# The feed-forward norm of a two-layer transformer: unscaled x transposed, gains in the high and low parts, the token's factor behind the products

**Trace summary.** The page is one execution under the profiler, slowest core; times in us unless marked ns, Lnnn a source line. Parts: engine busy times, 40 slices in busy tenths (PEclk is TensorE's granted clock), DMA queues, the critical chain, the costliest instruction groups (busy, mean ns, idle before and its releaser), DMA issues.

```text
span 1987.1 us, 27565 instructions
## 1 busy us (share of the span) xinstructions
PE 1912.1 (96%) x10719; PEld 1655.7 (83%) x10719; DVE 1477.9 (74%) x1251; ACT 1214.2 (61%) x1053; POOL 61.7 (3%) x71
## 2 busy tenths in 40 slices
PE   8998999999999999999899999999999999999997
PEld 8888998878879888998788888887888878888875
DVE  6767577354437857577478888888888888898887
ACT  5554464443334544555377777877777777877774
POOL 1010000000000010000010000000000000000100
PEclk9999999999999999999999999999999999999999
DMA  7456965465514553456489999999999999999995
GB/s 257 149 135 216 317 192 181 159 213 185 184 64 150 169 156 112 127 159 201 160 300 394 359 389 383 364 389 352 394 368 374 386 356 392 362 386 376 367 394 199
DMA packets 241267, 535.07 MB, mean 269 GB/s; under 512 B 10964, under 2 KB 33976, under 8 KB 240808
## 3 DMA queue, kind: packets, MB, share of 16 engines
q1 hardware_dynamic: 232224, 502.31, 71.5%
q10 hardware_dynamic: 5944, 22.82, 3.3%
q0 software_dynamic: 3024, 8.89, 1.8%
HBM read 526.50 MB, written 22.15 MB: 276 GB/s over the span
## 4 chain that ended last, share of the span: by engine, by line
PE 80%; DVE 10%; issue 5%; ACT 3%; DMA 1%; POOL 1%; DVEq 0%; ACTq 0%; POOLq 0%; SPq 0%
PE psum L498 25%; PE psum L500 24%; PE psum L499 24%; PE psum L489 4%; DVE work_r L1439 3%; PE psum L486 3%; DVE work L1439 2%; ACT work_r L1048 2%; ACT work L1045 1%; DMA work<-in_w_gate_exp_dram 1%; POOL pow_out L1016 1%; DVE work L1511 1%; DVE work L1461 0%; DVE inv_part L1439 0%; DVE work L1852 0%
## 5 line engine op out<-in xcount | busy, mean ns | idle before, releaser
L1439 DVE TENSOR_TENSOR work_r<-work,work_r 128x2048 fp32r<-128x2048 f32 (+1 forms) x569 | 1080.5, 1914 | 320.0 <-ACT work_r L1048 318.3
L1048 ACT ACTIVATE work_r<-work 128x2048 fp32r<-128x2048 f32 (+1 forms) x573 | 919.3, 1612 | 354.7 <-PE psum L500 281.1
L498 PE MATMUL psum<-work_r,work_r 128*128 128x512 f32 (+1 forms) x2920 | 1044.8, 358 | 26.6 <-DVE work_r L1439 15.1
L500 PE MATMUL psum<-work_r,work_r 128*128 128x512 f32 (+1 forms) x2920 | 1030.3, 353 | 0.0
L499 PE MATMUL psum<-work_r,work_r 128*128 128x512 f32 (+1 forms) x2920 | 1029.2, 352 | 0.0
L498 PEld LDWEIGHTS psum<-work_r,work_r 128*128 128x128 f32 x2920 | 553.3, 190 | 108.3 <-DVE work_r L1439 21.2
L500 PEld LDWEIGHTS psum<-work_r,work_r 128*128 128x128 f32 x2920 | 552.8, 189 | 76.3
L499 PEld LDWEIGHTS psum<-work_r,work_r 128*128 128x128 f32 x2920 | 553.8, 190 | 70.9
L1048 ACT ACTIVATE work<-psum 128x1024 f32<-128x1024 f32 (+2 forms) x65 | 58.4, 917 | 98.7 <-PE psum L500 42.9
L489 PE MATMUL psum<-const,work 128*128 128x128 f32 x732 | 99.1, 275 | 20.1 <-DVE work L1439 10.0
L1048 ACT ACTIVATE work_r<-psum 128x512 fp32r<-128x512 f32 (+1 forms) x100 | 69.2, 700 | 78.8 <-PE psum L489 65.3
(11 more groups left out here) (138 smaller groups left out, 518.0 us busy)
## 6 DMA issues: line engine op xcount, KB each, us to landing
work<-in_w_gate_exp_dram SPq DMA_DIRECT2D x112, 1024.0 KB, 7.4
work<-in_w_up_exp_dram SPq DMA_DIRECT2D x112, 1024.0 KB, 8.0
work<-in_w_down_exp_dram SPq DMA_DIRECT2D x112, 1024.0 KB, 7.1
work<-in_w_in_dram SPq DMA_DIRECT2D x128, 512.0 KB, 4.5
work<-in_w_gate_dense_dram SPq DMA_DIRECT2D x22, 512.0 KB, 4.0
work<-in_w_up_dense_dram SPq DMA_DIRECT2D x22, 512.0 KB, 5.0
work<-in_w_down_dense_dram SPq DMA_DIRECT2D x11, 1024.0 KB, 5.0
token_rows<-const_dram ACTq DMA_DIRECT2D x3, 3072.0 KB, 16.7
```

What stands on the lines that cost most here:

```text
L498: nc.tensor.matmul(o, a[0], b[0], start=first, stop=False, skip_group_check=not check)
L500: return nc.tensor.matmul(o, a[1], b[0], start=False, stop=last, skip_group_check=not check)
L1048: return nc.scalar.activation(o, i, ACT.Copy)
L1439: return v.tensor_tensor(o, a, b, op)
```

**Timings so far.**

| what | value |
|---|---|
| time, median of 3 runs | 1990.94 us (1987.32 to 1991.64) |
| time of the profiled execution | 1988.74 us |
| its span | 1987.1 us |
| TensorE busy | 1912.1 us, 96% |
| VectorE busy | 1477.9 us, 74% |
| ScalarE busy | 1214.2 us, 61% |
| chain that ended last | TensorE 80%, VectorE 10%, issue 5%, ScalarE 3% |
| granted TensorE clock from 401 to 404, 404 to 407, 407 to 410 and 410 to 414 us | 1.00, 0.58, 0.85, 1.00 of full speed |

**Reference program.**

```python
def rmsnorm(x, g):
    xf = x.astype(jnp.float32)
    y = xf * lax.rsqrt(jnp.mean(xf * xf, axis=-1, keepdims=True) + EPS)
    return (y * g.astype(jnp.float32)).astype(x.dtype)

def swiglu(h, w_gate, w_up, w_down):
    return (jax.nn.silu(h @ w_gate) * (h @ w_up)) @ w_down

for l in range(DEPTH):
    ...                                  # x = x + mixer, x = x + cross attention
    h = rmsnorm(x, norm_ffn[l])
    if l % 2 == 0:
        x = x + swiglu(h, w_gate_dense[l // 2], w_up_dense[l // 2], w_down_dense[l // 2])
    else:                                # router logits from h, softmax over the top 2
        x = x + moe_swiglu(h, w_router[l // 2], w_gate_exp[l // 2], w_up_exp[l // 2], w_down_exp[l // 2])
return rmsnorm(x, norm_final)
```

**Patch.** For the feed-forward norm alone, TensorE transposes x itself as soon as the last sum into x is made. The gain is loaded at the start with one feature per partition, and enters as a per-partition factor of the high and of the low part, in pieces of 128x256. In the dense layer the token's factor enters at SiLU's scale and at the multiplication by the up product. In the expert layer the router's logits carry no token factor; their difference is multiplied by it, and xn is made after the choice of experts. In the list `norm_ffn_T` comes ahead of `norm_ffn`, so squares and power follow the split. The fillers are 8 ahead of the transposes and 16 or 24 behind them, in place of 60 ahead.

```diff
-norm_ffn norm_ffn_T ffn""".split()
+norm_ffn_T norm_ffn ffn""".split()
-        gain = sb("gain", [P, 4 + 96])
+        gain = sb("gain", [P, 4 + 96 + DEPTH * KT])
+        def ffn_gain(layer, kt):
+            at = 4 + 96 + layer * KT + kt
+            return gain[:, at:at + 1]
 # TensorE, norm_T
                 if s == "norm_ffn":
-                    keep_busy(7, 60)
+                    src = x
+                    keep_busy(7, 8)
+                    wait_evacuated(pe, unit_index(layer, "x_o.1"))
...
-                pe.wait_ge(sem("xn_ready"), i + 1)
+                if s != "norm_ffn":
+                    pe.wait_ge(sem("xn_ready"), i + 1)
 # TensorE, ffn: gate_up
+                    if isinstance(g, int) and g == 0:
+                        pe.wait_ge(sem("norm_out"), 2 * 3 + j + 1)
 # TensorE, the first layer's norm_mix_T
-                            pe.wait_ge(sem("rows_in"), 16 * 3)
+                            pe.wait_ge(sem("rows_in"), 16 * 4)
+                            tr(psum[:, 3, SEQ:SEQ + DEPTH * KT], gain_rows[0:DEPTH * KT, 2, 0:P], DEPTH * KT)
 # TensorE, step ffn
-                        pe.wait_ge(sem("norm_out"), 2 * (4 * layer + 4))
                         if layer == 0:
+                            keep_busy(3, 16)
                             ffn(hT, NB, DENSE_GROUPS, 0)
                         else:
+                            keep_busy(3, 24)
+                            pe.wait_ge(sem("norm_out"), 2 * (4 * layer + 4))
 # ScalarE, at the start
+            act.dma_start(gain_rows[0:DEPTH * KT, 2, 0:P], t["norm_ffn"].rearrange("l (k p) -> (l k) p", p=P)) \
+               .then_inc(sem("rows_in"), 16)
 # ScalarE, norm_high
+                    if s == "norm_ffn":
+                        dst = halves(hT_router if layer else hT)[0]
+                        for q in range(4):
+                            kt = 4 * j + q
+                            last = f(dst[:, kt * SEQ:(kt + 1) * SEQ], pb(4 + 2 * j, 2)[:, q * SEQ:(q + 1) * SEQ], ACT.Copy,
+                                     scale=ffn_gain(layer, kt))
+                        last.then_inc(sem("norm_hi"), 1)
 # ScalarE, ffn: group
-                    f(silu_g[par][:, 0:wd].rearrange("p (b n) -> p b n", b=blocks), gate, ACT.Silu) \
-                        .then_inc(sem("silu_ready"), 1)
+                    for b in range(blocks):
+                        last_silu = f(silu_g[par][:, b * FF_UNIT:(b + 1) * FF_UNIT], gate[:, b, :], ACT.Silu,
+                                      scale=pow_out[:, b:b + 1])
+                    last_silu.then_inc(sem("silu_ready"), 1)
 # ScalarE, the order of steps
-                        if s == "norm_ffn" and layer == 0:
-                            for j in range(2):
-                                ffn_first(j)
                     elif s[-2:] == "_T" and s[:-2] in NORM_NO:
+                        if s == "norm_ffn_T" and layer == 0:
+                            ffn_first(0)
                         norm_high(layer, s[:-2])
+                        if s == "norm_ffn_T" and layer == 0:
+                            ffn_first(1)
 # ScalarE, the expert layer, behind the exponential of top_diff
+                            act.wait_ge(sem("xn_ready"), 4 * DEPTH)
+                            act.dma_start(GAIN_ROW, t["norm_final"].partition_broadcast(P)).then_inc(sem("gain_in"), 16)
 # VectorE, norm_low
+                    if s == "norm_ffn":
+                        for q in range(4):
+                            kt = 4 * j + q
+                            cols = slice(kt * SEQ, (kt + 1) * SEQ)
+                            last = v.scalar_tensor_tensor(halves(where)[1][:, cols], pb(4 + 2 * j, 2)[:, q * SEQ:(q + 1) * SEQ],
+                                                          ffn_gain(layer, kt), stored(where[0], where[2])[:, cols],
+                                                          ALU.mult, ALU.subtract)
+                        last.then_inc(sem("norm_out"), 1)
 # VectorE, ffn: group
-                    tt(v3(hid[par][:, 0:wd], blocks), v3(silu_g[par][:, 0:wd], blocks), up, ALU.mult) \
-                        .then_inc(sem("hidden_ready"), 1)
+                    for b in range(blocks):
+                        q = slice(b * FF_UNIT, (b + 1) * FF_UNIT)
+                        last_hid = v.scalar_tensor_tensor(hid[par][:, q], up[:, b, :], pow_out[:, b:b + 1], silu_g[par][:, q],
+                                                          ALU.mult, ALU.mult)
+                    last_hid.then_inc(sem("hidden_ready"), 1)
 # VectorE, the expert layer
-                        tt(top[:, 10, 0:2], tops[:, :, 1], tops[:, :, 0], ALU.subtract).then_inc(sem("top_diff"), 1)
                         tt(top[:, 0, :], top[:, 3, :], top[:, 4, :], ALU.add).then_inc(sem("chosen_ready"), 1)
+                        step(tt(top[:, 10, 0:2], tops[:, :, 1], tops[:, :, 0], ALU.subtract))
+
+                        tt(top[:, 10, 0:2], top[:, 10, 0:2], pow_out[:, 0:NB], ALU.mult).then_inc(sem("top_diff"), 1)
+                        dve.wait_ge(sem("gain_in"), 16 * 4 * DEPTH)
+                        for b in range(NB):
+                            last = v.scalar_tensor_tensor(xn[:, b, :], x[:, b, :], pow_out[:, b:b + 1], GAIN_ROW, ALU.mult, ALU.mult)
+                        last.then_inc(sem("xn_ready"), 1)
```

More of the change, by code:

```diff
@@ L1080, in norm_squares @@
                     wait_evacuated(act, unit_index(layer, "out1" if s == "norm_x" else "x_o.1"))
+                if s == "norm_ffn" and layer == 0:
+                    junk = [tile(4), tile(5)]
                 for b in range(NB):
@@ L1092, in norm_high @@
                     act.wait_ge(sem("norm_transposed"), 2 * i + j + 1)
-                    copy(dst[:, j * 1024:(j + 1) * 1024], pb(4 + 2 * j, 2)).then_inc(sem("norm_hi"), 1)
+                    if s == "norm_ffn":
[5 more added lines that the diff above has]
+                        last.then_inc(sem("norm_hi"), 1)
+                    else:
+                        copy(dst[:, j * 1024:(j + 1) * 1024], pb(4 + 2 * j, 2)).then_inc(sem("norm_hi"), 1)
                 if i == 0:
@@ L1099, in norm_high @@
                 nxt = t["norm_final"] if row == DEPTH else t[name][row]
-                act.wait_ge(sem("xn_ready"), i + 1)
+                if row == DEPTH:
+                    return
+                if s == "norm_ffn":
+                    act.wait_ge(sem("gain_in"), 16 * (i + 1))
+                else:
+                    act.wait_ge(sem("xn_ready"), i + 1)
                 act.dma_start(GAIN_ROW, nxt.partition_broadcast(P)).then_inc(sem("gain_in"), 16)
@@ L1414, in _ @@
                         if layer == 0:
+                            act.wait_ge(sem("pow_out"), POW.index((layer, "norm_ffn")) + 1)
                             ffn(DENSE_GROUPS, 0, NB, [0, 0])
@@ L1472, in norm @@
             def norm(layer, s):
-                norm_scale(layer, s).then_inc(sem("xn_ready"), 1)
+                if s == "norm_ffn":
+                    dve.wait_ge(sem("squares_ready"), 4 * layer + 4)
+                    power(layer, s, ss[:, :], NB, 1.0 / D)
+                    if layer == 0:
+                        v.memset(top[:, 17, 0:1], 0.0).then_inc(sem("xn_ready"), 1)
+                else:
+                    norm_scale(layer, s).then_inc(sem("xn_ready"), 1)
             def norm_low(layer, s):
@@ L1483, in norm_low @@
                     dve.wait_ge(sem("norm_hi"), 2 * i + j + 1)
+                    if s == "norm_ffn":
+                        for q in range(4):
[5 more added lines that the diff above has]
+                        last.then_inc(sem("norm_out"), 1)
+                        continue
                     if where is hT:
@@ L1650, in gains @@
                 v.tensor_copy(gain[:, 4:100], psum[:, 3, P:P + 96])
+                v.tensor_copy(gain[:, 100:100 + DEPTH * KT], psum[:, 3, SEQ:SEQ + DEPTH * KT])
                 v.tensor_copy(gain[:, 2:4], psum[:, 3, 2:4])
```

**Forecast.** TensorE, busy 96% of the span, was taken as bound, its restart set by the serial norm chain. Dense restart 5.6 + expert layer 1.7 + clock 0.9 - start 0.3 = 7.9 us, giving 1983 us, range 1979 to 1987.5.

**Effect.** The edit hardly moved the run time (-0.38%).

| | before | after |
|---|---|---|
| time, median | 1988.29 us (13 runs, 1986.58 to 1993.34) | 1980.81 us (13 runs, 1976.89 to 1985.90) |
| ratio, 95% interval | | 0.9962 (0.9953 to 0.9970) |
| span of the profiled execution | 1987.1 us | 1980.2 us |

A forecast was written before the change was run, and what follows sets the result against it.

The forecast's parts named there:

- The dense restart: Dense layer, last sum into x to first feed-forward product: the product starts after four scaled subtractions, near 397.6; gain 5.6 us.
- Router earlier by 4.4 us: Expert layer: transposes, four copies and eight subtractions let the router start at 988.6 instead of 993.0, a gain of 4.4.
- 1.7 us left of it in the expert layer: Expert layer: scaling of x (2.48 us) moves between choice of experts and selection, with one small multiply; 1.7 us stay.
- 0.9 us back from the clock: Dense restart: TensorE's gap shrinks from 2.6 to about 0.9 us; half of the clock's 1.7 us cost returns, 0.9 us.
- 0.3 us lost at the start: Kernel's start: one more small load, transpose and copy cost up to 0.3 us.
- The way to the other side: Fillers cut from 60 to 8: half clock some 15 us per layer, ending near 1997 us; slower given 0.04.
- The split SiLU and gating: Dense groups: the splits of SiLU and gating hide behind products; no cost was counted.

**Why the prediction was right.**

The main cause, stated outright: the change took the squares, the power, the scaling pass and half of the low part off the path between the last sum into x and the first product of the dense feed-forward, and that path went from 11.59 to 5.92 us. TensorE had only fillers and transposes there, and so this one stretch gives 5.67 us, where the medians differ by 7.5 and the two traces by 6.9. It is not mainly the clock: with fillers in TensorE's waits ahead of the first dense product and of the router, and nothing else changed, the kernel before still took 1987.79 us, and from there to the kernel after with its remaining long wait filled too it is 8.5 us by the ratios.

- **The forecast** was 1983 us, 7.9 us less than the 1990.94 us known then. Measured were 1980.81 against 1988.29 in the same comparison, 7.5 us less. The change of time is what was forecast. The distance of 2.2 us between 1983 and 1980.81 comes from the median before, which more runs lowered by 2.65 us. The sum came out so near partly by luck: of its four terms the first was met by its steps, the second fell short in the trace of the kernel after, and the third was met by other steps than those forecast.
- **The dense restart, 5.6 us forecast, 5.67 measured.** The forecast was that the weights' high part, their low part and four pieces of the norm's low part follow each other, and they did: 1.92 us from the last product on, 2.29 us, and 1.6 us where 1.7 was reckoned. Putting squares and power back in front cost 3.28 us of it, and making the first product wait for both halves cost 1.57 us. The rest, 0.8 us, was not tried by itself. The traces make it out of two parts: without the scaling pass VectorE starts on the weights' low part 1.6 us earlier (5.28 us behind the sum with squares and power in front, against 6.86 in the kernel before), and the norm's low part in eight small pieces takes 0.8 us longer up to the product than in two large ones (5.48 us from the start of the weights' low part to the first product where both halves are waited for, against 4.73).
- **Squares and power put back in front, alone,** took the kernel from 1980.81 to 1987.14 us, but by the distances in the traces only 4.2 of these 6.3 us are the chain in both layers. With fillers in the longer gaps it took 1981.83 us. An undo that lengthens a wait of TensorE measures the wait and what the clock does after it; to read the chain alone the gap has to be bridged.
- **Router earlier by 4.4 us: 4.30 measured.** The eight low pieces took 3.23 us, the router went from 11.59 to 7.29 us behind the sum.
- **1.7 us left of it in the expert layer: 0.50 in the profiled execution of the kernel after, and 2.17 in the runs whose clock held** (25.77 to 23.60). The scaling, 2.47 us between the choice of experts and the selection, gave back 2.1 us where 2.7 was reckoned. The step that missed is the clock at this place: the forecast left out that TensorE now idles 1.81 us ahead of the gather, and that the clock can fall there: the gather took 5.47 us in place of 3.74. With the gap filled or, in two other kernels, by luck, it took 3.84. That the scaling was the price was shown by moving it ahead of the choice of experts, where VectorE waits for the router anyway: the first expert product came another 2.16 us earlier, and the kernel took 1977.11 us.
- **0.9 us back from the clock: 0.96 in the profiled executions, by luck.** The forecast counted half of a fall of 1.7 us back, since TensorE's wait ahead of the dense layer shrinks. That fall vanished whole, 1.7 us, and 0.7 us was lost at the end of the dense layer, where the low clock met 4.6 us of products in place of 3.1. How much the low clock meets there differs by execution: from the first dense product to the next norm's power it is 199.06, 198.55 and 198.99 us in three kernels whose dense layers are the same. The Trainium skill, in TensorE: Matmul & The Clock Gate, section "HAM oscillation — how this bites in real kernels", tells that a wait of TensorE between bursts can leave the next burst at half clock; here the trace agrees at the 4.55 us wait ahead of the dense layer's last products in all eight profiles.
- **0.3 us lost at the start** fits, but on few traces. The dense sum starts 0.62 us later in the profiled execution. The same opening in the five variants of the kernel after put it at 390.04 to 391.92 us, and the opening of before at 391.70 and 389.77 us. Most of this spread goes with a fall of the clock between 55 and 65 us. Where it fell there, the sum starts at 391.53 to 392.32 us in four kernels with the new opening and at 391.70 in the one with the old; where it did not, at 390.04 and 390.57 against 389.77. Like against like, the new opening is about 0.2 and 0.5 us later.
- **The way to the other side**, TensorE restarting at half clock for some 15 us in each layer for want of fillers, did not come: the 60 fillers had bridged the wait for the scaled x, and now the transposes start 1.28 us behind the sum in place of 6.99. Ahead of the first dense product TensorE's wait shrank from 2.63 to 0.94 us, and the clock read 1.00 behind both restarts. The 15 us stood on no row: behind the dense restart of the kernel before the low clock had cost 1.7 us.
- **The split SiLU and gating** in the dense groups were put at nothing. The traces agree: with the clock at 1.00 behind the restart in both, the way from the first dense product to the next norm's power is 199.06 us in the kernel after and 199.43 in the kernel before with fillers.
- **Smaller pieces cost more each.** Eight low pieces of 256 columns took 3.22 us, where the two of 1024 took 2.35. The Trainium skill, in VectorE: DVE Perf Modes, section "The TRN2 errata — SBUF-src ops pay a fixed extra latency per instruction", says that each instruction pays a fixed cost that large tiles spread; the trace agrees, 0.87 us for six more instructions, although these read PSUM as well and multiply by the gain on top. The router waits for all eight. The dense product needs only four, 1.6 us, where one piece of 1024 columns took 1.22: splitting cost it some 0.4 us, an estimate from these two.

What stays open: the expert products take 970.6 to 972.3 us with the same code in all eight kernels. The traces show where the 0.66 us between the two profiles arise, but not why. Up to 877 us behind the first expert product VectorE's work on the weights runs within 0.15 us of the same places in the kernels before and after, in the kernel before with fillers, and in the kernel after with the gather's gap filled. In the next 12 us ScalarE waits for transfers of expert weights by different amounts. The kernel before, the kernel after, and the kernel before with fillers:

```profile
1886.30 1.92 ACT L1048 ACTIVATE work_r<-work 128x2048 fp32r<-128x2048 f32 x1 [1.98 <-DMA work<-in_w_down_exp_dram]
1889.65 1.91 ACT L1048 ACTIVATE work_r<-work 128x2048 fp32r<-128x2048 f32 x1 [1.43 <-DMA work<-in_w_gate_exp_dram]
```

```profile
1878.71 1.92 ACT L1061 ACTIVATE work_r<-work 128x2048 fp32r<-128x2048 f32 x1 [1.02 <-DMA work<-in_w_down_exp_dram]
1882.54 1.92 ACT L1061 ACTIVATE work_r<-work 128x2048 fp32r<-128x2048 f32 x1 [1.90 <-DMA work<-in_w_gate_exp_dram]
```

```profile
1885.04 1.92 ACT L1049 ACTIVATE work_r<-work 128x2048 fp32r<-128x2048 f32 x1 [1.05 <-DMA work<-in_w_gate_exp_dram]
```

TensorE idled 0.91 us behind these waits in the kernel before, 0.72 us in the kernel after, and not at all in the third. Why the weights come at different times there was not found.

**What to carry to other kernels.**

Where a serial chain separates two stretches of dense products, ask of each link whether the product needs it: a factor per row commutes with the product and can be applied behind it, where it hides, and the first product may start on the first half. What is moved must land in a wait of its engine, not on the next chain: the same scaling cost 2.2 us behind the choice of experts and nothing ahead of it. And a new wait of TensorE, here 1.81 us, is worth filling, since its clock may fall there; what that is worth on average the times here don't settle. An undo that lengthens such a wait has to be read with the wait filled.

**What was not expected of the hardware.**

- Whether the clock falls at a wait is not fixed by the wait's length. In one execution of the kernel before it fell behind 2.63 us ahead of the dense layer, and held behind 2.63 us ahead of the router. Behind 2.50 us ahead of the dense layer it held too (the kernel whose first product waits for both halves), and behind 4.55 us near the end of the dense layer it fell in all eight profiles. Behind 1.81 us ahead of the gather it fell once (5.47 us) and held twice (3.84 us). What decides was not found.
- The clock carries a good part of the spread between executions of one kernel. In the eleven runs of the kernel before with fillers, six at a mean clock of 0.993 to 0.995 took 1984.5 to 1987.8 us and five at 0.992 took 1989.8 to 1991.3 us. A single pair of executions can't weigh a change of 2 us here; the distance between two instructions in the trace can, to about 0.1 us.
